# Per-head sums of squares as rows in 32-column blocks, then turned; factor columns spread by turning; the second gate's tangent ahead of a rounding

**Trace summary.** The page is one execution under the profiler, slowest core; times in us unless marked ns, Lnnn a source line. Parts: engine busy times, 40 slices in busy tenths (PEclk is TensorE's granted clock), DMA queues, the critical chain, the costliest instruction groups (busy, mean ns, idle before and its releaser), DMA issues.

```text
span 1611.3 us, 22075 instructions
## 1 busy us (share of the span) xinstructions
PE 1590.6 (99%) x7779; PEld 1266.0 (79%) x7779; DVE 1006.9 (62%) x1631; ACT 741.2 (46%) x1287; POOL 658.0 (41%) x307
## 2 busy tenths in 40 slices
PE   7999999999999999999999999999999999999999
PEld 6688767777888888777778888787788888888887
DVE  6699586677337877777785056665586765566100
ACT  5423465565345555655553255454534444434220
POOL 4344563333454245344464332222254354444442
PEclk9999999999999999999999999999999999999999
DMA  6243322214333235211123322121333233333331
GB/s 213 80 118 92 92 79 66 66 53 143 92 105 98 60 107 173 79 53 53 53 67 92 92 66 66 53 66 53 112 100 97 79 105 94 102 91 103 93 98 59
DMA packets 40363, 143.38 MB, mean 89 GB/s; under 512 B 4494, under 2 KB 5166, under 8 KB 39894
## 3 DMA queue, kind: packets, MB, share of 16 engines
q1 hardware_dynamic: 37600, 131.96, 27.2%
q10 hardware_dynamic: 2678, 10.27, 1.9%
HBM read 137.63 MB, written 4.58 MB: 88 GB/s over the span
## 4 chain that ended last, share of the span: by engine, by line
PE 84%; issue 9%; POOL 3%; DVE 3%; ACT 1%; DMA 0%; POOLq 0%; DVEq 0%; ACTq 0%
PE bank L800 18%; PE bank L802 18%; PE bank L801 18%; PE bank L1461 4%; PE bank L1462 4%; PE bank L1463 4%; POOL w_lo L660 2%; PE bank L1347 2%; PE bank L852 1%; PE bank L853 1%; PE bank L851 1%; PE bank L1368 1%; PE bank L1356 1%; PE bank L1254 1%; PE bank L1260 1%
## 5 line engine op out<-in xcount | busy, mean ns | idle before, releaser
L660 POOL TENSOR_TENSOR w_lo<-w_raw,w_hi 128x1024 fp32r<-128x1024 f32 x241 | 589.7, 2450 | 917.5 <-ACT w_hi L1491 780.1
L800 PE MATMUL bank<-u_hi,w_hi 128*128 128x512 f32 x768 | 323.8, 422 | 2.5 <-ACT gm L2046 2.5
L1491 ACT ACTIVATE w_hi<-w_raw 128x1024 fp32r<-128x1024 f32 x197 | 207.3, 1056 | 210.7 <-PE bank L802 169.5
L802 PE MATMUL bank<-u_hi,w_lo 128*128 128x512 f32 x768 | 300.6, 391 | 0.0
L801 PE MATMUL bank<-u_lo,w_hi 128*128 128x512 f32 x768 | 299.7, 390 | 0.0
L800 PEld LDWEIGHTS bank<-u_hi,w_hi 128*128 128x128 f32 x768 | 144.4, 188 | 46.3 <-issue 13.5
L802 PEld LDWEIGHTS bank<-u_hi,w_lo 128*128 128x128 f32 x768 | 144.1, 188 | 31.4
L801 PEld LDWEIGHTS bank<-u_lo,w_hi 128*128 128x128 f32 x768 | 144.6, 188 | 30.3 <-issue 2.4
L1461 PE MATMUL bank<-u_hi,w_hi 128*128 128x512 f32 x288 | 112.0, 389 | 0.0
L1462 PE MATMUL bank<-u_lo,w_hi 128*128 128x512 f32 x288 | 112.0, 389 | 0.0
L1463 PE MATMUL bank<-u_hi,w_lo 128*128 128x512 f32 x288 | 112.0, 389 | 0.0
(11 more groups left out here) (484 smaller groups left out, 3394.2 us busy)
## 6 DMA issues: line engine op xcount, KB each, us to landing
w_raw<-weights SPq DMA_DIRECT2D x243, 512.0 KB, 3.6
xt<-x_t SPq DMA_DIRECT2D x8, 256.0 KB, 6.4
hank<-bias_dram ACTq DMA_DIRECT2D x8, 256.0 KB, 4.6
xt<-x_t ACTq DMA_DIRECT2D x1, 2048.0 KB, 8.6
h_dram<-h_res ACTq DMA_DIRECT2D x1, 2048.0 KB, 7.7
h_res<-h_dram ACTq DMA_DIRECT2D x1, 2048.0 KB, 7.5
out<-h_res SPq DMA_DIRECT2D x8, 256.0 KB
p_val<-p_t ACTq DMA_DIRECT2D x1, 512.0 KB, 10.8
```

Source lines behind the costliest of these rows:

```text
L660: pool.tensor_tensor(w_lo[:, j, :], w_raw[:, j, :], w_hi[:, j, :].bitcast(F32), ALU.subtract).then_inc(w_lo_ready, 1)
L800: pe.matmul(o, hi, xh, start=(i == 0), stop=False)
L802: mm = pe.matmul(o, lo, xh, start=False, stop=(i == n - 1))
L1491: act.activation(w_hi[:, c % RING, :], w_raw[:, c % RING, :], ACT.Copy).then_inc(w_hi_ready, 1)
```

**Starting point.**

| what | us |
| --- | --- |
| median of three runs | 1614.32 |
| lowest and highest | 1612.59, 1614.68 |
| the profiled execution's own time | 1613.07 |
| span of that execution in the trace | 1611.3 |
| TensorE matmuls busy | 1590.6 (99%) |
| VectorE busy | 1006.9 (62%) |
| ScalarE busy | 741.2 (46%) |
| POOL busy | 658.0 (41%) |

**Reference program.**

```
def rms_norm(x, g):
    xf = xf * lax.rsqrt(jnp.mean(xf * xf, axis=-1, keepdims=True) + NORM_EPS)
    return (xf * g.astype(jnp.float32)).astype(x.dtype)
...
q = (rms_norm(q_a, q_a_norm_g) @ w_uq).reshape(b, l, MLA_HEADS, MLA_QK_DIM)
kv = (rms_norm(kv_a, kv_a_norm_g) @ w_ukv).reshape(b, l, MLA_HEADS, MLA_NOPE + MLA_V_DIM)
...
q = rms_norm(q, q_norm_g)
k = rms_norm(k, k_norm_g)
```

**Patch.** Four things change together.

1. The squares of both queries are kept in tiles of their own (three tiles: pair 0's first query uses another place than later pairs' second) and squared over all 128 partitions; the 32 rows that hold the rotated features a second time count half, and the query sums weigh them so.
2. The sums are taken as rows: `head_rows` multiplies 32 columns of constant weights (`by_query`, `by_key`) with the squares, 512 tokens at once, into four blocks of 32 partitions of bank 2. ScalarE copies the bank to `sq_k` (`rows_copied`), TensorE turns it back in four transpositions (`head_columns`), and `head_roots` reads one column of each block.
3. `key_spread`, `spread_scale` and `spread_group` transpose the wide tile (or the column, repeated along the free dimension) and no longer multiply it by the identity.
4. The order in a pair moves: rows in step 2, their turn in step 3, `key_spread` at the end of step 4, the logits of the next pair's first step behind the gate products of step 5, the first head's keys at the end of step 4, and the second gate's tangent at the end of step 3 ahead of the rounding.

The diff, cut to its core (declarations of the new semaphores and of the moved tiles left out):

```diff
@@ spread_scale
-                    mm = pe.matmul(bank[b][:, c * P:(c + 1) * P], norm_col[:, k, c:c + 1].broadcast_to([P, P]),
-                                   ident[:, :], start=True, stop=True)
+                    mm = pe.transpose(bank[b][:, c * P:(c + 1) * P], norm_col[:, k, c:c + 1].broadcast_to([P, P]),
+                                      ident[:, :])
@@ spread_group
-                    mm = pe.matmul(bank[3][:, c * P:(c + 1) * P], std_y[:, c:c + 1].broadcast_to([P, P]), ident[:, :],
-                                   start=True, stop=True)
+                    mm = pe.transpose(bank[3][:, c * P:(c + 1) * P], std_y[:, c:c + 1].broadcast_to([P, P]), ident[:, :])
@@ TensorE, in place of query_sums and key_sums
+            def head_rows(p):
+
+                pe.wait_ge(head_sq, 3 * p + 3)
+                pe.wait_ge(act_freed, st["head_k"][p]["freed"][1])
+                for s in range(2):
+                    pe.matmul(bank[2][32 * s:32 * s + 32, :], by_query[:, :], sq_q[s and (2 if p else 1)][:, :],
+                              start=True, stop=True)
+                for s in range(2):
+                    mm = pe.matmul(bank[2][64 + 32 * s:96 + 32 * s, :], by_key[:, 32 * s:32 * s + 32], sq_k[:, :],
+                                   start=True, stop=True)
+                mm.then_inc(head_sums, 1)
+
+            def head_columns(p):
+
+                pe.wait_ge(sums_copied, p + 1)
                 for ti in range(NT):
+                    mm = pe.transpose(bank[2][:, ti * P:(ti + 1) * P], sq_k[:, ti * P:(ti + 1) * P], ident[:, :])
+                mm.then_inc(sums_turned, 1)
@@ key_spread
-                    mm = pe.matmul(bank[2][:, c * P:(c + 1) * P], r_wide[c // 2][:, c % 2, :], ident[:, :], start=True,
-                                   stop=True)
+                    mm = pe.transpose(bank[2][:, c * P:(c + 1) * P], r_wide[c // 2][:, c % 2, :], ident[:, :])
@@ TensorE, ahead of the loop
-            query_sums(0)
-            column_tile(last_out, of_y, part=(9, 12))
-            key_sums(0)
-            query_sums(1)
-            column_tile(last_out, of_y, part=(12, 16))
+            column_tile(last_out, of_y, part=(9, 11))
+            head_rows(0)
+            column_tile(last_out, of_y, part=(11, 14))
+            head_columns(0)
+            column_tile(last_out, of_y, part=(14, 16))
@@ TensorE, the head loop
-                if n + 3 < len(heads):
+                if n + 3 < len(heads) and not (more and i == 5):
                     head_logits(n + 3)
...
-                if more and i == 4:
-                    key_spread(p + 1)
                 last = n + 1 == len(heads)
                 if more:
                     column_tile(st["mix_gate"][2 * p + 1 + i // 4], of_u2, part=(i % 4 * 2, i % 4 * 2 + 2))
...
                 if more and i == 1:
                     project_query(2 * p + 3)
-                    query_sums(2 * p + 2)
+                if more and i == 5:
+                    head_logits(n + 3)
                 if more and i == 2:
-                    key_sums(p + 1)
-                    query_sums(2 * p + 3)
+                    head_rows(p + 1)
+                if more and i == 3:
+                    head_columns(p + 1)
+                if more and i == 4:
+                    key_spread(p + 1)
                 head_turn(n)
@@ ScalarE
+            def rows_copied(p):
+
+                act.wait_ge(head_sums, p + 1)
+                act.copy(sq_k[:, :], bank[2][:, :]).then_inc(sums_copied, 1)
@@ ScalarE, the head loop
-                if more and i == 4:
-                    mix_gate(2 * p + 1)
                 if n + 2 < len(heads):
                     head_probs(n + 2)
...
                 if more and i == 2:
                     query_squares(2 * p + 3)
+                    rows_copied(p + 1)
                 head_turned(n)
...
                 if more and i == 3:
+                    mix_gate(2 * p + 1)
                     after(st["head_q"][2 * p + 3])
@@ VectorE, head_roots
-                dve.wait_ge(head_sums, 3 * p + 3)
+                dve.wait_ge(sums_turned, p + 1)
...
-                dve.tensor_scalar(root_half[:, q], sums[:, q], 0.5, 0.5 * QK * EPS, ALU.mult, ALU.add)
+                dve.tensor_scalar(root_half[:, q].rearrange("p (s t) -> p s t", t=NT),
+                                  sums[:, :].rearrange("p (t s c) -> p t s c", t=NT, c=32)[:, 0:2, :, 0], 0.5,
+                                  0.5 * QK * EPS, ALU.mult, ALU.add)
@@ VectorE, the head loop
-                if more and i == 4:
-                    head_keys(2 * p + 2)
                 if n + 1 < len(heads):
                     head_scaled(n + 1)
...
                     if i == 4:
+                        head_keys(2 * p + 2)
                         head_keys(2 * p + 3)
```

More of the change, by code:

```diff
@@ L425, in build @@
         x2_ready = sem("x2_ready")
-        v_tok_ready = sem("v_tok_ready")
         norm_sums_in = sem("norm_sums_in")
@@ L486, in build @@
         k_s = at("k_s", 64, [P, 4, S])
-        sq_q = at("sq_q", 168, [P, S])
+        sq_q = [at(f"sq_q{i}", kb, [P, S]) for i, kb in enumerate((168, 164, 132))]
         sq_k = at("sq_k", 166, [P, S])
@@ L495, in build @@
         r_qk = at("r_qk", 207, [P, 2, 4 * NT])
-        in_half = at("in_half", 207.1875, [P, 2])
+        by_query = at("by_query", 207.125, [P, 32])
+        by_key = at("by_key", 207.59375, [P, 64])
         k_gain = at("k_gain", 207.25, [P, 2])
@@ L593, in build @@
         head_sums = sem("head_sums")
+        sums_copied = sem("sums_copied")
+        sums_turned = sem("sums_turned")
         k_ready = sem("k_ready")
@@ L1306, in rope_sums @@
                 for ti in range(NT):
-                    mm = pe.matmul(bank[7][:, ti:ti + 1], sq_q[NOPE:QK, ti * P:(ti + 1) * P],
+                    mm = pe.matmul(bank[7][:, ti:ti + 1], sq_q[0][NOPE:QK, ti * P:(ti + 1) * P],
                                    ones[NOPE:QK, 0:1], start=True, stop=True)
                 mm.then_inc(krope_summed, 1)
[L1311 to L1317, removed]
-                for ti in range(NT):
[L1319 to L1329, removed]
+            def head_rows(p):
[10 more added lines that the diff above has]
+                pe.wait_ge(sums_copied, p + 1)
+                for ti in range(NT):
+                    mm = pe.transpose(bank[2][:, ti * P:(ti + 1) * P], sq_k[:, ti * P:(ti + 1) * P], ident[:, :])
+                mm.then_inc(sums_turned, 1)
             def key_spread(p):
@@ L2017, in _ @@
             act.wait_ge(lo_ready, n_lo["kn"])
-            act.activation(sq_q[NOPE:QK, :], small2[NOPE:QK, :], ACT.Square).then_inc(krope_sq, 1)
+            act.activation(sq_q[0][NOPE:QK, :], small2[NOPE:QK, :], ACT.Square).then_inc(krope_sq, 1)
             for i in range(2, 7):
@@ L2025, in query_squares @@
                 tile_done(st["head_q"][h])
-                if h:
-                    act.wait_ge(head_sums, 3 * p + (1 if s else 0))
-                act.activation(sq_q[0:QK, :], bank[1][0:QK, :], ACT.Square).then_inc(head_sq, 1)
+                if p:
+                    act.wait_ge(head_sums, p)
+                act.activation(sq_q[s and (2 if p else 1)][:, :], bank[1][:, :], ACT.Square).then_inc(head_sq, 1)
             def key_squares(p):
                 tile_done(st["head_k"][p])
+                if p:
+                    act.wait_ge(sums_turned, p)
                 act.activation(sq_k[:, :], bank[2][:, :], ACT.Square).then_inc(head_sq, 1)
@@ L2072, in _ @@
             query_squares(1)
+            rows_copied(0)
             split_weights(st["ssd_out"][7]["parts"][0][0])
@@ L2800, in _ @@
             link(dve.tensor_scalar(trig[:, :], trig[:, :], gain("q_g", 0, P), None, ALU.mult))
-            link(dve.memset(sq_q[QK:P, :], 0.0))
+            for half in range(2):
+                r = slice(64 * half, 64 * half + 64)
+                dve.memset(by_query[r, :], 0.5 if half else 1.0)
+                dve.memset(by_key[r, 32 * half:32 * half + 32], 1.0)
+                ins = dve.memset(by_key[r, 32 - 32 * half:64 - 32 * half], 0.0)
+            link(ins)
             dve.sem_inc(latent_consts, 1)
@@ L2813, in head_roots @@
                 q, k = slice(0, 2 * NT), slice(2 * NT, 4 * NT)
-                dve.wait_ge(head_sums, 3 * p + 3)
+                dve.wait_ge(sums_turned, p + 1)
                 if p >= 2:
                     dve.wait_ge(rk_spread, p - 1)
-                dve.tensor_scalar(root_half[:, q], sums[:, q], 0.5, 0.5 * QK * EPS, ALU.mult, ALU.add)
-                link(dve.scalar_tensor_tensor(root_half[:, k], sums[:, k], 0.5 / QK,
-                                              krope_half[:, :, :].rearrange("p a b -> p (a b)"), ALU.mult, ALU.add))
+                dve.tensor_scalar(root_half[:, q].rearrange("p (s t) -> p s t", t=NT),
+                                  sums[:, :].rearrange("p (t s c) -> p s t c", t=NT, c=32)[:, 0:2, :, 0], 0.5,
+                                  0.5 * QK * EPS, ALU.mult, ALU.add)
```

(5 more changed lines are left out.)

**After the run.** Slower: a run takes 0.91% more time than it did.

The changed kernel takes 1627.6 us (median of five runs, 1626.86 to 1629.18) where the kernel before, on the same chip, takes 1614.15 (1612.59 to 1614.68): 1.0091 of the time, 95% interval 1.0080 to 1.0102. It is 13.5 us slower. Some executions of both kernels take about 1.6 us longer than their others; the two that were profiled are not among them and lie 13.8 apart (1613.07 and 1626.86).

The account below looks back on a forecast made before the run. TensorE's matmuls, 99% of the span, were taken to bound the kernel: 1613.07 - 3.5 (spreads) - 1.2 (ahead of the loop) + 14.7 (seven pairs) = 1623.0 us; 8-in-10 range 1611 to 1630.5, the forecast's own 1618 to 1627.

Parts of the forecast that it names:

- Spreads, rows, prologue: Eight spreads outside the loop save 3.5 us; rows save 0.8 per pair; the first pair ahead of the loop saves 1.2.
- the prediction's price: A spread by turning holds TensorE's queue 0.44 us instead of 0.88.
- T: Start of turn 3 in a pair of heads, at 1017.19 in the trace before; the chain's times count from it.
- Who is held: In seven pairs, second copy (T+2.35) and query-factor scaling (T+2.55) both wait for POOL's low part, until T+4.78.
- the earlier trace rows: Trace before the change: a 32-element VectorE scaling issued 0.05 ahead of POOL did not pass; the pair took 2.62 us.
- The wait: Seven pairs: late spread and keys make both heads' logits wait; 2.9 us lost less 0.8 saved, 2.1 per pair, 14.7.
- the prediction's sentence on that rule: If the first starter holds the port, copy passes, spread is on time, only the scaling waits; sum 1.4 us higher.
- A: Rival: roots not held, the copy passes, probabilities' scaling still waits; turn 6 at T+10.3, 1614.0, no change; chance 0.16.
- B: Rival: POOL begins after T+4.0, nothing on VectorE waits; turn 6 at T+9.35, 1607; 0.16 with anything else faster.
- C: Rival: the four row-sum blocks do not run together on TensorE; in two pairs 1630, one after another 1644; chance 0.08.
- D: Rival: turning a broadcast column needs two records, so spreads save nothing; +3.5 and another +3.5, 1630; chance 0.03.

Follow-up runs that it names:

- late-roots run: Changed kernel with one 16-element product of the roots done twice, so what follows on VectorE in the roots comes 0.21 us later: 1623.27 us, 1.0066.
- the kernel with the tangent back: Changed kernel with early rounding, and the second gate's tangent put back behind that rounding, so POOL starts earlier, inside the roots: 1618.32 us, 1.0036.
- the kernel without the scaling: Changed kernel with the eight-element scaling of the query factors left out, its factor put into the constant that multiplies the queries: 1610.66 us, 0.9986.
- the early rounding: Changed kernel with the ScalarE rounding that feeds POOL issued earlier, behind the second query head's squares: 1603.33 us, 0.9940.

**Why the prediction was right, and where it was not.**

**Spreads, rows, prologue.** Right. A spread is four records of 0.27 and the spreads alone gave 4.1, for 3.9 by the prediction's price; four blocks together cost 1.0 to 1.1, for 1.2; a pair saves 1.0, for 0.8. The Trainium skill, TensorEngine Tiling (Array Packing), section Theoretical Speedup, has up to 4x for such blocks; the trace agrees, four blocks in about the time of one (0.86). Outside the loop 5.0 came off, for 4.7.

**Times of the chain.** Roots at T+0.20, scaling at T+2.55, POOL at T+2.40, for T+0.20, T+2.55 and T+2.39.

**Who is held: the step that failed.** The prediction let the second copy and the scaling both wait for POOL, by the earlier trace rows. It read that row rightly: of the two instructions merged there the first waited, issued 0.05 ahead of POOL.

```profile
555.82 2.47 DVE L2657 TENSOR_SCALAR ends_diag<-squares_f,r_ac 32x32 f32<-32x32 f32 x1
```

But the row did not carry over. In seven pairs the second copy passed, 0.04 to 0.06 ahead of POOL (the lead that the sum had given it), and only the scaling was held; the spread was on time. POOL took 2.45 to 2.47 there instead of 2.39. The late-roots run shows how little decides: the same copy, 0.16 behind POOL, was held. The scaling of the earlier trace rows is as near the edge: in eleven of the twelve traces it starts 0.041 to 0.046 ahead of POOL and is held, and in the kernel with the tangent back it starts 0.049 ahead and passes:

```profile
554.24 0.23 DVE L2667 TENSOR_SCALAR ends_diag<-squares_f,r_ac 32x32 f32<-32x32 f32 x1
554.29 2.44 POOL L662 TENSOR_TENSOR w_lo<-w_raw,w_hi 128x1024 fp32r<-128x1024 f32 x1 [2.45 <-ACT w_hi L1492]
```

So at these leads the starts in the trace do not say who waits. VectorE had been idle for 0.15 ahead of that scaling, while the copy comes right behind another; ahead of the loop of the changed kernel the scaling of the factors, right behind the copies, starts 0.004 ahead of POOL (931.34) and passes in 0.17. That the idle time makes the difference is likely, but no run changes it alone. The Trainium skill, SBUF — State Buffer, section SBUF: two separate sides, gives the port to whichever of VectorE and POOL starts first, for the whole instruction, and names two SBUF inputs among what wants it. The rows agree where the starts lie further apart (issued 0.10 ahead of POOL a product passes in 0.18, issued 0.11 behind it the next step takes 2.31); by its start in the trace the scaling at 555.82, 0.05 ahead and held, does not.

**The wait.** It moved from the spread to the logits, as the prediction's sentence on that rule has it, but cost less than forecast, not 1.4 more in all: first keys ready T+8.2 for T+8.46 (the maximum comes right behind the held scaling, at T+4.92 for T+5.03, and the keys start 1.87 behind it, for 2.00), turn 6 at T+11.38 at full clock for T+11.64, 1.56 lost a pair for 2.1.

**The term that was missing.** The forecast knew no clock in the head loop: before the change TensorE's longest wait in the loop was 0.8. A single wait of 1.97 to 1.99 is followed by the lower level in six pairs of seven: 8.4 us. The two misses, 7 x 0.54 = 3.8 too much for the wait and 8.4 too little for the clock, leave 4.6 too little in the loop. Outside it 0.8 more came off than forecast (5.0 and the start 0.5 earlier, for 4.7), which gives the 1626.86 of the profiled execution, 3.8 above the sum (1623.07 before rounding); the median is 0.7 higher. That the total came within 0.3% is in part luck, the cancelling of two misses.

**The rivals.** A (roots not held) is the kernel without the scaling: 1610.7, for 1614. B (POOL misses the chain) is the early rounding: 1603.3, for 1607. Neither happened in the changed kernel: its eight-element scaling was held, and POOL met the chain. Once an edit makes their order of events, turn 6 comes where they put it (T+10.25 for T+10.3, T+9.20 for T+9.35), and the totals are 3 to 4 us lower than theirs. C and D are out by the rows of the timeline.

What stays open is why one pair's equal wait leaves the clock alone, and two of seven in the late-roots run, and what decides between VectorE and POOL at leads under 0.05.

**What to carry to other kernels.**

When an edit moves work on ScalarE, follow it one engine further: here a tangent issued first moved POOL's subtraction by 0.6 us, onto the only chain that had just become longer. Price a small instruction on a contended port by the instruction that it may wait for, not by its size, and see which of the two is issued first; where their starts lie within 0.05 us, count on neither. And a wait of TensorE can cost more than its length where it is one long rest, as in six of seven pairs here: spread it, fill it, or move its cause, and test the parts of a change alone before keeping the sum.

**What was unexpected in the hardware.**

- Eight elements a row on VectorE took 2.33 to 2.34 us instead of 0.17, held by POOL; so did a step of 16 elements with two SBUF inputs (2.31).
- An instruction of VectorE that started 0.041 to 0.046 ahead of POOL waited 2.47 us for it, in eleven traces; in one, 0.049 ahead, it passed in 0.23. A copy right behind another passed 0.04 ahead.
- One rest of TensorE of 1.97 us was followed by half the granted clock from 1024.96 to 1028.37, and longer in pair 4, where turn 6 to turn 7 took 3.61 instead of 2.25; three rests of 1.14, 0.79 and 0.6 in the same stretch left it at 1.00. A single rest of 1.04 ahead of the loop had a fall behind it in two traces of twelve.
- Fourteen useless matmul instructions made a kernel 8.8 us faster.
